# A hybrid encoder layer on eight cores: output tiles of pass 0 spread out, transposes of pass 1 split between two engines

**Profile.** The page is one execution under the profiler, slowest core; times in us unless marked ns, Lnnn a source line. Parts: engine busy times, 40 slices in busy tenths (PEclk is TensorE's granted clock), DMA queues, the critical chain, the costliest instruction groups (busy, mean ns, idle before and its releaser), DMA issues.

```text
span 509.4 us, 8057 instructions; the slowest of 8 cores (504.3 to 509.4 us)
## 1 busy us (share of the span) xinstructions
PE 470.2 (92%) x2289; PEld 208.5 (41%) x2289; DVE 329.8 (65%) x487; ACT 274.3 (54%) x526; POOL 34.2 (7%) x85
## 2 busy tenths in 40 slices
PE   1779969998759999999999999999999999999993
PEld 1336434533324434443444434443444434443441
DVE  3202895825587817885579638883688648752975
ACT  5335557774635467447564577436654653447252
POOL 5800100100000100010000000010000000000000
PEclk9988999999979999999999999999999999999998
DMA  7999998407515921187116911384118221411124
GB/s 199 155 161 170 268 226 229 147 0 121 211 43 124 251 121 43 68 209 260 44 41 133 314 51 75 97 224 186 42 41 193 98 84 41 137 72 42 42 82 166
DMA packets 45117, 66.37 MB, mean 130 GB/s; under 512 B 27809, under 2 KB 30994, under 8 KB 45074
## 3 DMA queue, kind: packets, MB, share of 16 engines
q1 hardware_dynamic: 39680, 56.93, 36.9%
q0 software_dynamic: 5360, 8.91, 11.7%
q10 hardware_dynamic: 34, 0.01, 0.0%
HBM read 51.68 MB, written 16.78 MB: 134 GB/s over the span
## 4 chain that ended last, share of the span: by engine, by line
PE 82%; DVE 6%; DMA 5%; issue 3%; POOL 2%; ACT 2%; DVEq 0%; ACTq 0%; POOLq 0%
PE ps_all L335 53%; PE ps_all L434 22%; DMA w_in_sb<-w_in 4%; PE ps_all L399 2%; POOL w_in_sb L966 2%; PE ps_all L411 2%; PE ps_all L417 1%; DVE tpost L876 1%; DMA xin<-x 1%; DVE sB L817 1%; ACT xT L521 1%; PE ps_all L344 0%; DVE sA L817 0%; DVE sA L822 0%; DVE sA L813 0%
## 5 line engine op out<-in xcount | busy, mean ns | idle before, releaser
L335 PE MATMUL ps_all<-xT,w_in_sb 128*128 128x512 bf16 x1352 | 305.8, 381 | 5.2 <-DMA w_in_sb<-w_in 2.9
L335 PEld LDWEIGHTS ps_all<-xT,w_in_sb 128*128 128x128 bf16 x1352 | 129.5, 99 | 168.8 <-issue 24.7
L434 PE MATMUL ps_all<-w_out_sb,YT 128*128 128x512 bf16 x512 | 117.2, 384 | 10.1 <-DVE tpost L876 10.1
L876 DVE SCALAR_TENSOR_TENSOR tpost<-ps_all,rstd_y,postw_bc 128x1024 f32<-128x1024 f32 x32 | 41.0, 1282 | 81.7 <-ACT rstd_y L497 81.7
L434 PEld LDWEIGHTS ps_all<-w_out_sb,YT 128*128 128x128 bf16 x512 | 49.8, 99 | 72.8 <-issue 15.9
L489 ACT ACTIVATE junk<-ps_all 128x1024 bf16<-128x1024 f32 x32 | 32.7, 1023 | 76.2 <-PE ps_all L434 76.2
L817 DVE SCALAR_TENSOR_TENSOR sB<-sA,wcol 128x525 f32<-128x525 f32 (+1 forms) x48 | 36.5, 760 | 5.0
L883 DVE TENSOR_TENSOR xr<-tpost,xr 128x1024 f32<-128x1024 f32 x28 | 34.3, 1225 | 5.2 <-DVE tpost L876 5.2
L489 ACT ACTIVATE junk<-xin 128x1024 bf16<-128x1024 f32 x32 | 33.7, 1053 | 4.2 <-DMA xin<-x 3.0
L484 ACT ACTIVATE E<-ps_all 128x512 bf16<-128x512 f32 x64 | 34.7, 608 | 0.4 <-issue 0.2
L484 ACT ACTIVATE sgc<-ps_all 128x512 f32<-128x512 f32 x24 | 14.3, 597 | 29.3 <-PE ps_all L335 29.3
(11 more groups left out here) (85 smaller groups left out, 345.0 us busy)
## 6 DMA issues: line engine op xcount, KB each, us to landing
xin<-x SPq DMA_DIRECT2D x32, 512.0 KB, 9.2
xr<-x SPq DMA_DIRECT2D x28, 512.0 KB, 11.6
out<-xr SPq DMA_DIRECT2D x28, 512.0 KB, 2.6
w_in_sb<-w_in POOLq DMA_DIRECT2D x8, 288.0 KB, 27.4
out<-xin SPq DMA_DIRECT2D x4, 512.0 KB, 2.6
w_in_sb<-w_in POOLq DMA_DIRECT2D x8, 224.0 KB, 11.5
w_in_sb<-w_in POOLq DMA_DIRECT2D x8, 192.0 KB, 20.0
w_out_sb<-w_out POOLq DMA_DIRECT2D x5, 256.0 KB, 61.9
```

Of the source, the lines that this page charges most:

```text
L335: ins = e.matmul(ps[:, b, :], lhsT=weights(name, kb), rhs=xT[c % 2][:, kb, :], start=(kb == 0), stop=(kb == KB - 1))
L434: ins = e.matmul(ps[:, b + half, :], lhsT=YT[c % 2][:, kb, i * 128:(i + 1) * 128], rhs=w_out_sb[:, kb, half * 512:(half + 1) * 512], start ...
L876: e.scalar_tensor_tensor(out=tpost[:].rearrange("p (a f) -> p a f", a=2), in0=ps[:, b:b + 2, :], scalar=rstd_y[:, i:i + 1], in1=postw_bc[: ...
```

**Timings so far.**

| | before |
|---|---|
| median of 3 runs | 510.48 us (508.57 to 511.19) |
| the profiled execution, its own time | 510.91 us |
| its span, slowest core (0) | 509.4 us (all cores 504.3 to 509.4) |
| TensorE matmul busy | 470.2 us, 92% |
| DVE, ACT, POOL busy | 329.8, 274.3, 34.2 us |
| chain that ended last | PE 82%, DVE 6%, DMA 5%, issue 3% |
| granted TensorE clock, core 0 | 0.984 of full speed on average |

**Reference program.**

```python
def hybrid_layer(x, mem, pre_w, mem_norm_w, w_in, conv_w, pool_w, pool_scale, w_kv, w_out, post_w):
    h = rmsnorm(x, pre_w)
    proj = h @ w_in                                  # 1024 -> 2816
    xc, bg, cg, gc, xp, gp, q, ga = jnp.split(proj, splits, axis=-1)
    y_conv = bg * short_conv_causal(cg * xc, conv_w)           # width 3
    y_pool = multiscale_pool(xp, pool_w, pool_scale)           # windows 2, 4, 8, 16
    y_att = memory_attention(q, rmsnorm(mem, mem_norm_w), w_kv)  # 4 heads, 256 memory tokens
    y = jnp.concatenate([y_conv * jax.nn.silu(gc),
                         y_pool * jax.nn.silu(gp),
                         y_att * jax.nn.silu(ga)], axis=-1) @ w_out
    return x + rmsnorm(y, post_w)
```

**Change tried.** In TensorE's order the four transposes of pass 1 (`t`) move from behind the last projection block of pass 0 to around it: two ahead of `bg2`, two behind. Their results are copied out half by ACT and half by DVE, where ACT did all four, and DVE scales the input of pass 1 (`input_scale`) ahead of the third pool chain and `conv_u`. The third pool chain of pass 0 moves behind the conv gates. Of the output tiles of pass 0, the second and third are made later and the fourth moves into pass 2, behind its `xp` blocks. On ACT the conv taps of pass 1 come earlier, between the exponentials. On DVE the posts come later, and `turned(2)` comes before the third post.

```diff
--- before.py
+++ after.py
@@ -35,19 +35,22 @@
 
     order = [("params",), ("T", 0), ("first",)]
     order += [("in", "gc0", 0), ("in", "gc1", 0), ("foldT",), ("in", "gc2", 0), ("fold",)]
-    order += blocks("xp", 3, 0) + blocks("xc", 3, 0) + blocks("cg", 3, 0) + blocks("bg", 3, 0)
-    order += [("t", 1, pr) for pr in range(4)]
+    order += blocks("xp", 3, 0) + blocks("xc", 3, 0) + blocks("cg", 3, 0)
+    order += [("in", "bg0", 0), ("in", "bg1", 0), ("t", 1, 0), ("t", 1, 1), ("in", "bg2", 0), ("t", 1, 2), ("t", 1, 3)]
 
     order += blocks("xp", 3, 1) + blocks("gp", 3, 1)
     order += [("in", "gc0", 1), ("mT",), ("in", "gc1", 1), ("k",), ("in", "gc2", 1), ("v",)] + blocks("ga", 2, 1)
     order += [("s", 0, 0, 0), ("in", "xc0", 1), ("s", 0, 0, 1), ("in", "xc1", 1), ("s", 0, 1, 0), ("in", "xc2", 1)]
     order += [("s", 0, 1, 1), ("in", "q0", 1), ("attn", 0, 0), ("in", "q1", 1), ("attn", 0, 1)]
     order += [("s", 1, 0, 0), ("in", "cg0", 1), ("s", 1, 0, 1), ("in", "cg1", 1), ("s", 1, 1, 0), ("y", 0, 0)]
-    order += [("in", "cg2", 1), ("s", 1, 1, 1), ("y", 0, 1), ("attn", 1, 0), ("in", "bg0", 1), ("attn", 1, 1)]
-    order += [("in", "bg1", 1), ("y", 0, 2), ("in", "bg2", 1), ("y", 0, 3)]
+    order += [("in", "cg2", 1), ("s", 1, 1, 1), ("attn", 1, 0), ("in", "bg0", 1), ("y", 0, 1), ("attn", 1, 1)]
+    order += [("in", "bg1", 1), ("in", "bg2", 1), ("y", 0, 2)]
     for c in range(2, nch):
         more = c + 1 < nch
-        order += blocks("xp", 3, c) + blocks("q", 2, c) + blocks("gp", 3, c)
+        order += blocks("xp", 3, c)
+        if c == 2:
+            order += [("y", 0, 3)]
+        order += blocks("q", 2, c) + blocks("gp", 3, c)
         order += blocks("gc", 3, c) + blocks("ga", 2, c) + [("y", c - 1, 0)]
         order += [("s", c, 0, 0), ("in", "xc0", c), ("s", c, 0, 1), ("in", "xc1", c)]
         order += [("s", c, 1, 0), ("in", "xc2", c), ("s", c, 1, 1), ("y", c - 1, 1)]
@@ -609,14 +612,14 @@
                 pool_in(0, j)
             for j in range(3):
                 conv_in(0, j)
-            for i in range(4):
-                input_sumsq(1, i)
+                input_sumsq(1, j)
+            input_sumsq(1, 3)
             input_rstd(1)
+
+            transposed(1, 0)
+            transposed(1, 1)
             for j in range(3):
                 tap(0, j)
-
-            for pr in range(4):
-                transposed(1, pr)
             for j in range(3):
                 pool_in(1, j)
             for i in range(2):
@@ -660,25 +663,26 @@
             input_rstd(2)
             exps(1, 0, 0)
             exps(1, 0, 1)
+            tap(1, 0)
             exps(1, 1, 0)
             post_norm(0, 0)
+            tap(1, 1)
             exps(1, 1, 1)
+            tap(1, 2)
+            recip(1, 0)
             post_norm(0, 1)
-            recip(1, 0)
-            tap(1, 0)
             recip(1, 1)
-            tap(1, 1)
-            tap(1, 2)
             for i in range(2):
                 input_sumsq(3, i)
             post_norm(0, 2)
             for i in range(2, 4):
                 input_sumsq(3, i)
             input_rstd(3)
-            post_norm(0, 3)
             for c in range(2, NCH):
                 for j in range(3):
                     pool_in(c, j)
+                if c == 2:
+                    post_norm(0, 3)
                 for p in range(2):
                     query(c, p)
                 silu_table()
@@ -891,16 +895,19 @@
             pool_weights()
             fold_rows()
             fold_out()
-            for j in range(3):
-                pool_chain(0, j)
+            pool_chain(0, 0)
+            pool_chain(0, 1)
+            for i in range(4):
+                input_scale(1, i)
             for j in range(3):
                 conv_u(0, j)
-            for i in range(4):
-                input_scale(1, i)
+            transposed(1, 2)
+            transposed(1, 3)
             conv_tap1(0)
             conv_tap0(0)
             for j in range(3):
                 conv_gate(0, j)
+            pool_chain(0, 2)
             mem_scale()
             for j in range(3):
                 pool_chain(1, j)
@@ -913,21 +920,24 @@
             post(0, 0)
             conv_u(1, 2)
             conv_tap1(1)
+            conv_tap0(1)
+            attn_out(1, 0)
+            conv_gate(1, 0)
             post(0, 1)
-            attn_out(1, 0)
-            conv_tap0(1)
-            conv_gate(1, 0)
             attn_out(1, 1)
             conv_gate(1, 1)
-            post(0, 2)
             conv_gate(1, 2)
             turned(2)
+            post(0, 2)
             for c in range(2, NCH):
-                post(c - 2, 3)
+                if c > 2:
+                    post(c - 2, 3)
                 if c + 1 < NCH:
                     for i in range(4):
                         input_scale(c + 1, i)
                 pool_chain(c, 0)
+                if c == 2:
+                    post(0, 3)
                 pool_chain(c, 1)
                 pool_chain(c, 2)
                 if c + 1 < NCH:
```

**Estimate beforehand.** TensorE, busy for 92% of the span, was taken to set the time. Output tiles −8.2 us, transposes +6.5 us and low clock +1.5 us sum to −0.2 us: 510.3 us, range 505.5 to 514.5.

**After the run.** New time over old: 1.0067, so slower.

The change makes the kernel slower: 513.81 us against 510.48 us (medians of eleven), a ratio of 1.0067 with a 95% interval of 1.0049 to 1.0086. The profiled execution took 511.27 us, the shortest of those timed; the slowest cores of the others end 1 to 4 us later than the 509.7 us of this one. Some executions of most kernels, of the old one too, run at a lower clock on a whole die and are left out of the ratios and of the times of the experiments; without its one such execution the change has a median of 513.6 us, with which the experiments are compared, and the first two of these keep two executions each.

What follows compares the result with a forecast made beforehand.

Steps and rivals of the forecast that it cites:

- gain of 8.2 us at the output tiles: Pass 0 output tiles: spreading them removes TensorE waits and slow matmuls, less two waits left over; 8.2 us gained.
- 12.3 less 4.2: Output tiles: 10.1 us waits plus 2.2 us slow matmuls, less 1.3 us before the third tile and 2.9 us entering pass 2.
- loss of 8.0 us at the transposes of pass 1: Pass 1: memory transposes move from 88.0 to about 94.5 us, 6.5 us lost, plus 1.5 us of low clock behind the wait.
- The 10.1 us of old waits: Old kernel, pass 0 output tiles: three TensorE waits for the tile pair to be read out, 10.1 us.
- The mechanism at the transposes: Pass 1: the moved third pool chain delays its history, ScalarE's third pool copy, memory sums, scaling and transposes; 6.5 us lost.
- The wait of TensorE for the first conv gate: Pass 1, second projection: waits about 4.7 us for its bank, the first gate coming behind four DVE copies near 77.5 us.
- The strongest way to a slower end: Clock falls at both new waits and the one before pass 2, giving back 4 us more: 514.5 us; slower had chance 0.27.

**Why the prediction was wrong.**

The forecast was no change, 510.3 us, as the sum of a gain of 8.2 us at the output tiles (its own terms, 12.3 less 4.2, give 8.1) and a loss of 8.0 us at the transposes of pass 1 (6.5 us of delay, 1.5 us of low clock). Measured were 513.81 us against 510.48 us, a ratio of 1.0067 (1.0049 to 1.0086): within the range of 505.5 to 514.5 us, but slower by more than the noise.

**The main cause of the slower end is the transposes half of the change.** Alone it took 522.8 us, where the kernel before took 509.8 us: 13.0 us lost. The output-tile half alone took 501.0 us: 8.8 us gained. Their sum, +4.2 us, is near the +3.3 us of the whole.

**The gain at the tiles was sized well, in part by luck.** The two small waits forecast to be left over, 1.3 us before the third tile and 2.9 us at the first block of pass 2, are in the trace, with 1.0 and 2.3 us. The 10.1 us of old waits were those of one core; on the seven others they were 7.2 to 8.6 us, but there the low clock behind them cost more, so that waits and slow matmuls came to 11.9 us on the mean of the eight, against 12.3 us counted. Not counted was that the granted clock falls behind the new wait before pass 2, where 24 matmuls took 7.12 instead of 5.34 us. By these readings the gain is about 7 us; that the measured 8.8 us lies nearer to the forecast rests on two executions.

**The mechanism at the transposes was right.** The third pool chain, moved behind the conv gates, ran from 82.1 to 87.5 us; GpSimd's copy of its history, ScalarE's third pool copy, the memory sums and the memory scaling followed in a row; and the memory transposes started at 94.43 us, forecast 94.5 us. That these agree to 0.1 us is luck: the forecast was counted from a core of the old kernel that reached the transposes of pass 1 late (71.6 us, the mean 69.1 us), and 94.43 us is the new kernel's latest core, the others having 91.6 to 93.0 us. The delay of 6.9 us on the mean of the eight cores is near the 6.5 us forecast. With only this chain put back ahead of the scaling the kernel took 510.3 us and was no longer slower than the kernel before (ratio 1.0009, 0.9988 to 1.0030). The wait of TensorE for the first conv gate, forecast as 4.7 us, was 4.4 us on every core; it took back what TensorE had won by reaching the transposes earlier.

**The step that failed is the loss at the transposes, 8.0 us forecast and 13.0 us measured: it put the landing of pass 1's input at nothing.** The instants of the chain (first gate at 77.5 us, pool copy at 88 us) were counted from this input as core 0 of one execution of the old kernel had it, where no sum of squares waited for a load. But the change moves the scaling of this input ahead of 5.4 us of pool chain and 1.9 us of conv products on VectorE, which used to hide a late tile: in the old kernel sums of squares waited for a load on seven of eight cores, and yet the scaling waited for them on three only, for 1.0 us at most. With the change the sums waited for a tile on all eight cores of the profiled execution, VectorE stood idle for 3.6 to 6.6 us before the scaling, TensorE waited 1.0 to 3.3 us for the transposes behind it, and the core whose tile came last, by over 2 us, was the slowest (509.7 us, the others 507.0 to 508.5 us). In the other executions the slowest core ended at 510.9 to 513.3 us. The time is that of the slowest core, and this is where most of the missing 5 us lies: with the transposes half alone the mean of the eight cores lost 9.6 us, and the slowest core stood 5.8 us above the mean, where it stood 2.3 us.

That this is a cause and no mere company was shown by holding back the loads which pass 1 does not need yet, so that its tiles land earlier: the changed kernel then took 508.9 us, and the old kernel with the same edit did not move (ratio 0.9993, 0.9973 to 1.0012). With the tiles early the changed kernel stands at a ratio of 0.9979 (0.9956 to 1.0002) to the kernel before, which is the no change that was forecast. The held loads belong to GpSimd's and SyncE's queues. The Trainium skill (DMA: Bandwidth & Descriptors, section "Issuing engines are not separate DMA queues") says that DMAs of different issuing engines run on the same 16 DMA engines and interleave. The traces agree: the load of the fourth tile took 13.9 to 15.9 us with the change and 8.5 to 9.7 us with the other loads held, and the last sum of squares of this input starts at 60.3 to 63.5 us and at 55.6 to 60.4 us.

**What stays open.** The two remedies, 3.0 and 4.5 us by the ratios, were not run together, and they need not add up: with the tiles early, VectorE has only 0.6 to 0.7 us of idle time left before the scaling, which the pool chain cannot fill. The two halves alone have two executions each. How much of the loss is the wait for the first gate with the low clock behind it (48 matmuls in 13.16 us, against about 10.4 us at full clock) is read from the traces and was not isolated.

**The chances.** The strongest way to a slower end was given as a clock that falls at every new wait and before pass 2, for 514.5 us (the 4 us it names, added to the forecast, give 514.3). The clock did fall at all three waits on all eight cores, and the time came out near that, but not for this reason. The extra 2.7 us behind the first gate's wait was mostly covered, as the trace reads, since TensorE had to wait for the memory scaling anyway. And with the other loads held the clock still fell, behind the first two waits on all eight cores and before pass 2 on six, and the kernel took 508.9 us. What was missing is the late input.

**What to carry to other kernels.**

Before work is moved up in the order of an engine, ask for the latest time at which its input can come, on all cores and not on the one in the trace: work that stood ahead of it was also the cover for that input, and behind it that work can no longer fill the wait (VectorE stood idle for up to 9.96 us with a pool chain of 5.4 us behind). Before work is moved down, follow everything that waits for its last output, small copies by other engines included. And a change of two halves is worth splitting: here the output tiles alone gain 8.8 us, and the transposes give it all back.

**What was not expected of the hardware.**

The granted clock fell behind a wait of only 2.34 us at the entrance of pass 2, with a wait of 1.01 us 6 us earlier: on the slowest core 24 matmuls then took 7.12 us. With the output tiles alone the same wait was followed by 24 matmuls in 5.67 us on two cores and in 7.0 to 7.3 us on the six others, so the fall is not decided by the wait's length alone.

A load of 512 KB issued at about 47 us landed 18 us later on one core, beside the loads of weights and memory tokens. With those held back, the load of the same tile took 8.5 to 11.0 us, in either kernel.
